# Sixteen decode tokens in three token chunks of 384, 384 and 272 in a pooling, gated-MLP and SwiGLU layer

**Profiler page.** One profiled execution on the slowest core, in us unless ns is written; L12 is line 12 of the kernel. 1 busy time (PEld: TensorE's weight loads), 2 busy tenths in 40 slices (PEclk: granted clock), 3 DMA queues, 4 the chain that ended last, 5 costly groups with the idle time before them and its releaser, 6 DMA issues.

```text
span 882.3 us, 13022 instructions; the slowest of 8 cores (876.1 to 882.3 us)
## 1 busy us (share of the span) xinstructions
PE 830.3 (94%) x4584; PEld 392.5 (44%) x4584; DVE 366.0 (41%) x601; ACT 247.1 (28%) x448; POOL 142.6 (16%) x174
## 2 busy tenths in 40 slices
PE   1689999999999999999997999999999999999996
PEld 1334444445444444444443444444544444444442
DVE  2448544447322211134557594434631212114446
ACT  3643422225311111120126543222441111110012
POOL 2420011021201010000225201201120101000003
PEclk9989999999999999999999999999999999999999
DMA  8995336666884746266367951567678475455304
GB/s 209 201 141 66 72 39 74 79 102 91 95 97 51 94 51 82 40 93 96 48 139 243 155 66 25 73 82 103 80 87 104 54 90 72 60 84 84 60 18 174
DMA packets 102482, 81.05 MB, mean 92 GB/s; under 512 B 5324, under 2 KB 96964, under 8 KB 102403
## 3 DMA queue, kind: packets, MB, share of 16 engines
q0 software_dynamic: 94048, 58.10, 51.6%
q1 hardware_dynamic: 7390, 20.88, 7.4%
q10 hardware_dynamic: 981, 1.24, 0.6%
HBM read 129.76 MB, written 9.01 MB: 157 GB/s over the span
## 4 chain that ended last, share of the span: by engine, by line
PE 88%; DMA 5%; DVE 3%; issue 1%; SPq 1%; ACT 1%; POOL 1%; DVEq 0%; POOLq 0%; ACTq 0%
PE ps L346 86%; DMA ring<-w_in 2%; DMA xbuf<-xs 2%; PE ps L396 1%; SPq L304 1%; DVE hb L384 1%; DVE ps L644 1%; ACT hT L404 0%; POOL rs L364 0%; DVE shr L536 0%; DVE shr L544 0%; DVE ovl L549 0%; DVE ovl L649 0%; PE ps L593 0%; DVEq L917 0%
## 5 line engine op out<-in xcount | busy, mean ns | idle before, releaser
L346 PE MATMUL ps<-hT,ring 128*128 128x512 bf16 (+1 forms) x2720 | 497.0, 338 | 7.4 <-DMA ring<-w_in 3.9
L346 PEld LDWEIGHTS ps<-hT,ring 128*128 128x128 bf16 x2720 | 228.0, 98 | 263.3 <-issue 11.5
L346 PE MATMUL ps<-ring,ovl 128*128 128x512 bf16 (+1 forms) x1020 | 224.3, 379 | 0.0
L739 DVE TENSOR_TENSOR ovl<-ftmp,ps 128x512 bf16<-128x512 f32 (+1 forms) x110 | 62.3, 583 | 248.4 <-PE ps L346 245.1
L346 PEld LDWEIGHTS ps<-ring,ovl 128*128 128x128 bf16 (+1 forms) x1020 | 97.7, 97 | 118.8 <-issue 4.3
L737 ACT ACTIVATE ftmp<-ps 128x512 f32<-128x512 f32 (+1 forms) x110 | 56.6, 514 | 246.2 <-PE ps L346 246.1
L355 ACT ACTIVATE junk<-xbuf 128x1024 bf16<-128x1024 f32 (+1 forms) x47 | 49.6, 1055 | 139.4 <-DVE xbuf L861 60.7
L364 POOL TENSOR_TENSOR rs<-ms,mhalf 128x1 f32<-128x1 f32 (+1 forms) x68 | 55.5, 819 | 176.4 <-DVE ms L360 176.4
L825 DVE TENSOR_TENSOR xbuf<-xbuf,ps 128x512 f32<-128x512 f32 (+1 forms) x68 | 46.7, 687 | 54.7 <-PE ps L346 54.7
L346 PE MATMUL ps<-ovl,ring 128*128 128x512 bf16 (+1 forms) x320 | 63.2, 337 | 0.0
L707 DVE TENSOR_TENSOR shr<-shr,ps 128x512 f32<-128x512 f32 (+1 forms) x40 | 23.4, 584 | 91.9 <-PE ps L346 91.9
(11 more groups left out here) (76 smaller groups left out, 378.9 us busy)
## 6 DMA issues: line engine op xcount, KB each, us to landing
ring<-w_gate POOLq DMA_DIRECT2D x22, 512.0 KB, 8.5
ring<-w_up POOLq DMA_DIRECT2D x22, 512.0 KB, 10.8
xbuf<-xp SPq DMA_DIRECT2D x16, 512.0 KB, 8.7
ring<-w_in POOLq DMA_DIRECT2D x16, 512.0 KB, 10.4
ring<-w_down POOLq DMA_DIRECT2D x8, 1024.0 KB, 10.2
ring<-w_in POOLq DMA_DIRECT2D x6, 1024.0 KB, 18.9
yp<-ybuf SPq DMA_DIRECT2D x11, 512.0 KB, 3.2
ring<-w_out POOLq DMA_DIRECT2D x4, 1024.0 KB, 13.4
```

Of the source, the lines that this page charges most:

```text
L346: ins = e.matmul(out=out, lhsT=lhs_fn(i), rhs=rhs_fn(i), start=(i == 0), stop=(i == n - 1))
L739: P.op('dve', lambda e: e.tensor_tensor(out=actT[:, f, c0:c0 + W], in0=ftmp[:, fi, :W], in1=PS[bU][:, :W], op=ALU.mult), reads=[('ftmp', f ...
```

**Starting point.**

- median of 3 runs: 889.79 us (888.06 to 893.38)
- span of the profiled execution, slowest core: 882.3 us (cores 876.1 to 882.3)
- TensorE busy: 830.3 us, 94%, 4584 matmuls
- VectorE busy: 366.0 us, 41%
- ScalarE busy: 247.1 us, 28%
- GpSimd busy: 142.6 us, 16%
- chain that ended last: TensorE 88%, DMA 5%, VectorE 3%
- mean granted TensorE clock, core 0: 0.990

**Reference program.**

```python
h = rmsnorm(x, g_mix)                         # (T, 1024)
proj = h @ w_in                               # (T, 3584)
a, z = proj[..., :512], gelu(proj[..., 512:1536])
gate_a, gate_b = sigmoid(proj[..., 1536:2560]), sigmoid(proj[..., 2560:])
pa = pool_mixer(a)        # window means (2, 4, 8, 16) less a, then 128x128 w_pool, * s_pool
sg, v = spatial_gating(z) # u * (causal 128x128 mix of the normed v within a chunk + b_s)
x = x + (gate_a * (pa @ w_pool_out) + gate_b * (sg @ w_gmlp_out)) @ w_out
h2 = rmsnorm(x, g_ffn)
x = x + (silu(h2 @ w_gate) * (h2 @ w_up)) @ w_down      # D_FF = 2816
y = rmsnorm(x, g_final)
```

**Change tried.** In the first half, `nts` is now 384 (tiles 0 to 2), 384 (3 to 5) and 272 (6, 7 and the decode tile). The last chunk's group holds prompt and decode columns in one bank, and its emptying is split where the two need different work. The small pooling matmul of the decode tokens is now issued with its VectorE operation as one item of the deferred list. The second half keeps 512 and 512.

```diff
@@
-            nts = [(0, 512, [0, 1, 2, 3]), (512, 512, [4, 5, 6, 7])]
             if s == 0:
                 tts.append((8, NSMP, TPS))
-                nts.append((TPS, NSMP, [8]))
+                nts = [(0, 384, [0, 1, 2]), (384, 384, [3, 4, 5]), (768, 256 + NSMP, [6, 7, 8])]
+            else:
+                nts = [(0, 512, [0, 1, 2, 3]), (512, 512, [4, 5, 6, 7])]
+            chunk_of = {t_: c_ for (c_, w_, tl_) in nts for t_ in tl_}
@@ pooling input
-                    if c0 < TPS:
-                        P.op('act', lambda e, b=b, ai=ai, c0=c0, W=W: e.activation(
-                            out=AB[:, ai, 16 + c0:16 + c0 + W], in_=PS[b][:, :W], func=AF.Copy),
-                             reads=[], writes=[('ab', ai, c0), ('ps', b)])
-                    else:
-                        P.op('act', lambda e, b=b, g=g, W=W: e.activation(
-                            out=aTs[:, g, :], in_=PS[b][:, :W], func=AF.Copy),
+                    Wp = min(W, TPS - c0)
+                    P.op('act', lambda e, b=b, ai=ai, c0=c0, W=Wp: e.activation(
+                        out=AB[:, ai, 16 + c0:16 + c0 + W], in_=PS[b][:, :W], func=AF.Copy),
+                         reads=[], writes=[('ab', ai, ci), ('ps', b)])
+                    if Wp < W:
+                        P.op('act', lambda e, b=b, g=g, Wp=Wp, W=W: e.activation(
+                            out=aTs[:, g, :], in_=PS[b][:, Wp:W], func=AF.Copy),
                              reads=[], writes=[('aTs', g), ('ps', b)])
@@ small pooling matmul of the decode tokens
-                        OP('pe', mm_group(PS[b][:, 0:NSMP], ...
-                        OP('dve', lambda e, b=b, g=g, w=w: e.scalar_tensor_tensor( ...
+                        def smp_ops(g=g, w=w):
+                            b = bank()
+                            P.op('pe', mm_group(PS[b][:, 0:NSMP], ...
+                            P.op('dve', lambda e: e.scalar_tensor_tensor( ...
+                        if defer:
+                            deferred_ops.append(smp_ops)
+                        else:
+                            smp_ops()
@@ u and the spatial mix: every chunk now has the prompt part
+                    ptl = [t_ for t_ in tl if t_ < 8]
+                    n_pt = len(ptl)
+                    Wp = n_pt * 128
...
+                    P.op('dve', lambda e, bS=bS, g=g, n_pt=n_pt, Wp=Wp: e.tensor_tensor(
+                        out=PS[bS][:, :Wp].rearrange("p (j i) -> p j i", j=n_pt),
+                        in0=PS[bS][:, :Wp].rearrange("p (j i) -> p j i", j=n_pt),
+                        in1=bs_rep[:, g:g + 1, :].to_broadcast([128, n_pt, 128]), op=ALU.add),
+                         reads=['bs_rep'], writes=[('ps', bS)])
+                    P.op('dve', lambda e, bS=bS, fi=fi, g=g, c0=c0, Wp=Wp: e.tensor_tensor(
+                        out=sgT[:, g, c0:c0 + Wp], in0=ftmp[:, fi, :Wp], in1=PS[bS][:, :Wp], op=ALU.mult),
+                         reads=[('ftmp', fi)], writes=[('sgT', g, c0), ('ps', bS)])
+                    if Wp < W:
                         bS = bank()
...
-                            out=sgT[:, g, c0:c0 + W], in0=stmp[:, :W], in1=ftmp[:, fi, :W], op=ALU.mult),
+                            out=sgT[:, g, TPS:TW], in0=stmp[:, :], in1=ftmp[:, fi, Wp:W], op=ALU.mult),
@@ w_out and w_down: which chunk a token tile reads
-                    c0n = 0 if slot < 4 else (512 if slot < 8 else TPS)
+                    c0n = chunk_of[slot]
```

More of the change, by code:

```diff
@@ L165, in build_nc @@
         xstage = [ABf[:, 0:D], ABf[:, D:2 * D], shr[:, 0:D], shr[:, D:2 * D]]
-        AB_RES = [('ab', a_, k_) for a_ in range(2) for k_ in ('h', 0, 512)]
+        AB_RES = [('ab', a_, k_) for a_ in range(2) for k_ in ('h', 0, 1, 2)]
         SHR_RES = ['t1', 't2'] + [('gab', a_, b_) for a_ in range(2) for b_ in range(2)]
@@ L500, in build_nc @@
                 ai = g % 2
-                abres = [('ab', ai, 'h'), ('ab', ai, 0), ('ab', ai, 512)]
+                abres = [('ab', ai, k_) for k_ in ('h', 0, 1, 2)]
                 if s == 0:
@@ L506, in build_nc @@
                          reads=[('halo', g)], writes=[('ab', ai, 'h')])
-                for (c0, W, tl) in nts:
+                for ci, (c0, W, tl) in enumerate(nts):
                     b = bank()
@@ L576, in pool_chain @@
                     if s == 0:
[L577 to L585, removed]
+                        def smp_ops(g=g, w=w):
+                            b = bank()
+                            P.op('pe', mm_group(PS[b][:, 0:NSMP],
+                                                lambda i: stb[:, i, g * 128:(g + 1) * 128],
+                                                lambda i: sel[:, i, g, :], 2),
+                                 reads=['stb', 'stb1', 'sel'], writes=[('ps', b)])
+                            P.op('dve', lambda e: e.scalar_tensor_tensor(
+                                out=pooled[:, g, TPS:TW], in0=aTs[:, g, :], scalar=(1.0 / w - 1.0),
+                                in1=PS[b][:, 0:NSMP], op0=ALU.mult, op1=ALU.add),
+                                 reads=[('aTs', g)], writes=[('pooled', g, 's'), ('ps', b)])
+                        if defer:
+                            deferred_ops.append(smp_ops)
+                        else:
+                            smp_ops()
                 pool_chain(defer=(g == 3))
@@ L591, in b4 @@
                         b = bank()
-                        pres = [('pooled', g)] if c0 < TPS else [('pooled', g, 's')]
+                        pres = [('pooled', g)] + ([('pooled', g, 's')] if c0 + W > TPS else [])
                         P.op('pe', lambda e, b=b, g=g, c0=c0, W=W: e.matmul(
@@ L631, in build_nc @@
                          reads=[], writes=[('ftmp', fi), ('ps', bU)])
[L632 to L652, removed]
@@ new lines, in build_nc, with spat @@
+                    ptl = [t_ for t_ in tl if t_ < 8]
+                    n_pt = len(ptl)
+                    Wp = n_pt * 128
+                    bS = bank()
+                    def spat(e, bS=bS, g=g, ptl=ptl):
+                        ins = None
+                        for j, tslot in enumerate(ptl):
+                            ins = e.matmul(out=PS[bS][:, j * 128:(j + 1) * 128],
+                                           lhsT=vtok[:, tslot, g * 128:(g + 1) * 128], rhs=wsT[:, g, :],
+                                           start=True, stop=True)
+                        return ins
@@ new lines, in build_nc @@
+                    P.op('pe', spat, reads=[('vtok', t) for t in ptl] + [('wsT', g)],
+                         writes=[('ps', bS)])
+                    P.op('dve', lambda e, bS=bS, g=g, n_pt=n_pt, Wp=Wp: e.tensor_tensor(
[3 more added lines that the diff above has]
+                         reads=['bs_rep'], writes=[('ps', bS)])
@@ L661, in build_nc @@
                              reads=['w00', 'b0'], writes=['stmp', ('ps', bS)])
-                        P.op('dve', lambda e, fi=fi, g=g, c0=c0, W=W: e.tensor_tensor(
-                            out=sgT[:, g, c0:c0 + W], in0=stmp[:, :W], in1=ftmp[:, fi, :W], op=ALU.mult),
+                        P.op('dve', lambda e, fi=fi, g=g, Wp=Wp, W=W: e.tensor_tensor(
+                            out=sgT[:, g, TPS:TW], in0=stmp[:, :], in1=ftmp[:, fi, Wp:W], op=ALU.mult),
                              reads=['stmp', ('ftmp', fi)], writes=[('sgT', g, c0)])
```

**Outcome.** New time over old: 0.9887, so faster.

| | before | after |
|---|---|---|
| median | 886.48 us (10 runs, 882.68 to 893.38) | 876.97 us (10 runs, 874.19 to 880.18) |
| ratio after / before | | 0.9887, 95% interval 0.9858 to 0.9917 |
| span of the profiled execution | 882.3 us (cores 876.1 to 882.3) | 874.6 us (cores 867.3 to 874.6) |
| mean granted TensorE clock of the eight cores | 0.990 to 0.996 | 0.986 to 0.991 |

The kernel is faster by 9.5 us in the medians and by 1.1% in the ratio, which is 10.0 us of 886 (7.4 to 12.6 us). The first three runs of the kernel before had a median of 889.79 us; the ten runs here have 886.48. In the later set of runs, from which the experiments come, the kernel before had a median of 885.61 us over 13 executions; one of them (1028.21 us), and one of the ten with five chunks of 208 columns (896.59 us), had cores at a lower clock and are left out of the ratios.

The account below looks back on a forecast made before the run. The prediction took TensorE to bound the kernel where the change acts: 10 us saved on weight tiles, less 1 to 1.5 us in the gated u and perhaps some tenths, net 8.5 to 9 us less, so 881 us, range 877 to 885.5.

Parts of the forecast that it names:

- The strongest rival: First half: matmuls of 272 and 384 columns pay 25 ns more each for visible weight loads, 925 us; chance of slower 0.03.
- The main terms of the sum: First half: 17 ns less per weight tile, 608 tiles: feed-forward 6 us, gates 3, two stages before 1; 10 us.
- the give-back: Gated-u stage: TensorE already waits for VectorE, which gets some 0.3 us more for each of four groups; 1 to 1.5 us lost.
- The cover for the last token tile's norm: Feed-forward's first chunk covers the last token tile's norm with 2.6 us in place of 3.5; may cost some tenths more.

**Why the prediction came out low in the amount and just outside its range.**

**What made the kernel faster.** The gain is the price of short matmuls. In the first half each 128x128 weight tile was applied to 512, 512 and 16 token columns. The 16 columns cost 25.5 ns though at 0.42 ns a column they are worth 7, and 384 + 384 + 272 cost 162.5 + 162.5 + 115.6 = 440.6 ns against 215.8 + 215.8 + 25.5 = 457.1. From the stages' lengths in the traces, 192 tiles in the gates gave 3.1 us and 352 in the feed-forward 5.65 us, 16.1 ns a tile; the pooling input gave 0.5. With the new chunks in the feed-forward alone the kernel took 0.9928 of the time before (0.9900 to 0.9956), and the feed-forward with `w_out` 5.66 us less, while the other stages kept their lengths.

The Trainium skill, "TensorE: Matmul & The Clock Gate", section "Wait — 56ns, not 53.3ns?", states that start to start never drops below about 25 ns however small N is. It also gives a fixed cost of about 2.5 ns for each matmul at the full clock. The traces agree with both: 25.5 ns at 16 columns and 25.4 at 48, and 2.5 ns over the columns (0.417 ns each) at 208, 384 and 512.

**The strongest rival: that weight loads or uneven chunks were what one paid for.** The prediction's way to the other side was that longer chunks would still pay some 25 ns for each weight load that shows. With five chunks of 208 columns in the feed-forward, 672 more matmuls, each with its load, cost 1.7 us, 2.5 ns each. With 496, 496 and 48 a block of the feed-forward took 7.10 us, between 7.06 with the new chunks and 7.31 before. So the price hangs on a matmul being short, not on evenness, and a load behind a longer matmul costs next to nothing. Since every short matmul has a load of its own, what sets the 25 ns, the matmul or the load, stays open.

**The main terms of the sum were right.** The prediction took 17 ns a tile: 6 us in the feed-forward, 3 in the gates and 1 in the two stages before. Measured were 16.1 ns a tile, 5.65 us, 3.1 us and, in the first of the two stages (the pooling input), 0.5.

**The step that failed is the give-back in the stage that makes the gated u.** There VectorE now has a third pair of adds and multiplies. The prediction took 1 to 1.5 us for it, and with the gain of about 0.5 us on that stage's own tiles the stage should have got 0.5 to 1 us longer. It got shorter, from 22.62 to 22.16-22.55 us. The prediction read TensorE's waits for VectorE in this stage and passed over another one: 1.10 us in front of the decode tokens' small matmul, for ScalarE to empty the bank that this matmul had been given far ahead. Either edit of the diff removes it. With the small matmul's bank taken when it is issued, and nothing else changed, the stage took 21.25 us; with the new chunks and the bank still taken ahead (where the last feature group's decode pooling comes out wrong, as another group overwrites the bank) it took 21.70, on one of four cores 22.09, and the small matmul no longer waited.

VectorE's extra work is real: a group's adds and multiplies took 3.08 us against 2.77 before, the 0.3 us that was forecast. With this stage alone put back to 512, 512 and 16 in the changed kernel, it went from 22.16-22.55 us to 21.04-21.34, and TensorE's waits for VectorE from 2.3 us to 1.4. So there the chunks cost 1.1 us net, some 1.6 before the gain on its tiles, a little over the forecast. But with the bank taken ahead the same chunks made the stage shorter, 22.62 to 21.70, so what they cost is no fixed price.

**The cover for the last token tile's norm.** The first feed-forward chunk is computed while the last token tile is normalised, and the prediction allowed some tenths of a microsecond for its getting shorter. It covers 2.6 us in place of 3.45, and TensorE waited 1.00 us for the last tile's normalised rows; but the wait of 0.78 us behind it, for ScalarE's copy of the transposed tiles, went away (the second chunk reads only tiles 3 to 5). The net is about 0.2 us.

**The absolute time.** The prediction gave 881 us, 8.8 below the median of 889.79 us from three runs, with a range of 877 to 885.5. Measured were 876.97 us, 9.5 below the ten-run median of 886.48. Of the 4.0 us between forecast and result, 3.3 are the time before, which the three runs put too high, and 0.7 are the change itself, which the miss of about 1 us in the give-back more than covers. As a ratio that is 0.990 forecast against 0.9887 (0.9858 to 0.9917), which agrees. That the result fell 0.03 us outside the range and not just inside is chance: the ten runs of the changed kernel alone spread over 6 us.

**What stays open.** In the profiled execution after, cores had a mean granted clock of 0.986 to 0.991, against 0.990 to 0.996 before, and part of that lay in the unchanged second half (0.83 for 17 us on the slowest core, where before had 1.00, which made that stretch 2 us longer). All ten executions of the changed kernel were like it, 0.983 to 0.996. The kernels that have the new chunks in all stages, or in all but one, and differ elsewhere were run on another occasion, and their profiled executions had 0.987 to 0.996 and 32.1 to 32.2 us on every core in the stages where the changed kernel's trace has up to 34.3. That speaks for the occasion and against the chunks, but the changed kernel itself was not run again then, so it isn't shown. If the chunks have no hand in it, the change is worth a little more than measured.

**What to carry to other kernels.**

Where a remainder of a few columns rides as a matmul group of its own beside full ones, price it from starts in the trace, not from its columns, and multiply by the number of weight tiles: here 16 columns cost 25.5 ns, as much as 48, and spreading the tokens over three wide chunks gave 16 ns for each of some 600 tiles. Keep the chunks above that floor, here about 55 columns (an estimate: 25.5 less 2.5 ns, at 0.417 ns a column); that they're even doesn't matter. When a change gives work to one engine in a stage, list all waits of the bottleneck engine there, with their releasers, and ask which of them each edit in the diff moves, those that look like bookkeeping too. And set a range on the ratio, wide enough for the scatter of the time before.

**What the runs showed of the hardware that I had not expected.**

Weight loads are nearly free behind matmuls of 208 columns: TensorE took 5256 loads in place of 4584 for 1.7 us more. A matmul of 48 columns took 25.4 ns, no more than one of 16. And a PSUM bank that is given out early in the program and used late can cost a wait, here 1.1 us, that was gone when the groups around it were cut otherwise.
